# Rotary embedding in a two-block transformer kernel: the swap of halves as a VectorE shuffle on paired columns instead of a TensorE product

## The chip, the core and the metric

The kernel runs on one core of a Trainium2 chip. The metric is the device time of one execution in microseconds; lower is better. TensorE (PE) multiplies, VectorE (DVE) and ScalarE (ACT) work elementwise, GpSimd (POOL) here only splits weights, and SyncE (SP) issues the loads of weights. Each engine takes its instructions in the order in which they are written and waits on semaphores for the others.

## The reference

A sequence of 512 positions with 1024 features goes through two transformer stacks of two layers each, in fp32. Every layer has attention of several kinds and a gated feed-forward part. What matters here is the rotary embedding, which stands in four kinds of attention: retention (first stack, both layers), sliding-window attention and MLA (second stack, layer 0), and dilated attention (second stack, layer 1):

```python
def rope(x, positions):
    dh = x.shape[-1]
    inv_freq = ROPE_THETA ** (-jnp.arange(0, dh, 2, dtype=jnp.float32) / dh)
    ang = positions.astype(jnp.float32)[..., None] * inv_freq
    c = jnp.cos(ang)[:, :, None, :]
    s = jnp.sin(ang)[:, :, None, :]
    x1, x2 = jnp.split(x.astype(jnp.float32), 2, axis=-1)
    return jnp.concatenate([x1 * c - x2 * s, x2 * c + x1 * s], axis=-1).astype(x.dtype)
```

Heads have 64 features (32 rotary ones in MLA). So each feature is multiplied by a cosine and added to its partner, half a head away, multiplied by a signed sine.

## The kernel before, in words

Activations lie with features on the 128 partitions and the 512 positions along the free axis: a tile is 128x512, two heads of 64. Weights stream from memory as 508 chunks of 128x1024, each the weights of one output tile. SP loads a chunk into one of two raw buffers (`w_raw`). GpSimd splits it with two instructions into `w_hi` (the value rounded to fp32r, L443) and `w_lo` (the rest, L445), in a ring of four slots: chunk c+4 is split when TensorE is done with chunk c. One linear tile is 24 matmuls of 128x512 (8 tiles of 128 inputs, times three products of high and low parts, `products`, L488).

The order is written out by hand as pieces. In attention, `schedule` runs a pipeline over tiles of 128 queries: S (scores, TensorE, L630, into one of two PSUM banks `pd`; VectorE adds the mask, takes the maximum and frees the bank, L187), N (ScalarE has taken the exponential; VectorE takes the reciprocal of the sum, L191, and scales the probabilities, L171), T (TensorE transposes them, L638; ScalarE copies), O (TensorE multiplies with the values, L649). Between them stand the pieces that prepare the next pair of heads. In dilated attention ("dil", eight pairs of heads) these are Cq, Ck, Rq, Cv, Rk, Tv: the three linear tiles, the two rotations, and the transposition of the values. Cq stands after S 1, Ck after S 2, Rq after S 3, Cv after S 4, Rk after S 5, Tv after S 6. Retention's Cq to Tv stand in the same way, for its first pair of heads in the neighbourhood attention ahead of it. Sliding-window attention ("swa") has Cq and Rq for each of four pairs and one rotated key tile ahead; MLA has one linear piece and two rotations (Rq, Rq2) for each of four pairs, and one rotated key ahead. That makes 38 rotations.

A rotation takes the linear tile, which ScalarE has copied to `qs`. `rot` (L551) multiplies `qs` on TensorE with a 128x128 permutation (`swap64`, `swap96`) into a `pd` bank, in fp32. `roped` on VectorE then has a product of `qs` with the cosines (SBUF and SBUF), a product of the bank with the signed sines (PSUM and SBUF), their sum, and, where the norm's root isn't folded into the tables, a product with the root:

```python
v.tensor_tensor(pair2[:, 0], qs[:, q % 2], rope[:, tables], ALU.mult).then_inc(dc, 1)
c = n.at("dc", n.take("dc"))
i = full_d(False)
v.tensor_tensor(pair2[:, 1], pd[i % RD][:, :], rope[:, tables + 1], ALU.mult).then_inc(pd_done, 1)
```

Behind each linear tile of values, VectorE also multiplies ScalarE's copy by the norm's root (`late_scale`, tile `work`). The program starts with SP's loads of parameters and of five constant matrices; VectorE waits for them before it lets ScalarE go on (`const_in`, then `set_up`).

Of the kernel before, what the change touches and what calls it, by code (L numbers as in the profile page):

```python
# [15 lines left out]
P = 128  # L16
# [14 lines left out]
DELTA = S + MAX_REACH  # L31
EPS = 1e-6
# [40 lines left out]
NCHUNK = 2 * chunk_counts()[0] + chunk_counts()[1] + chunk_counts()[2]  # L73

# [64 lines left out]
class InOrder:  # L139
# [37 lines left out]
    def tensor_copy(self, *args):  # L177
        self.wait()
        return Signalled(self.vector.tensor_copy(*args), self)

# [133 lines left out]
def build(nc, dram):  # L314
    ctx = ExitStack()
    with ctx:
# [24 lines left out]
        mats = sb("mats", [P, 5, P])  # L341
        ident, blockones, ones, swap64, swap96 = (mats[:, k] for k in range(5))
        par = sb("par", [P, NCOL])
        epst = sb("epst", [P, 2])
# [64 lines left out]

        def col(name, k=0):  # L410
            return par[:, COLS[name] + k:COLS[name] + k + 1]
# [4 lines left out]
        @block.sync  # L416
        def _(sp):
            sp.dma_start(par[:], dram["par"]).then_inc(const_in, 16)
            sp.dma_start(mats[:], dram["mats"]).then_inc(const_in, 16)
            for k in range(KT):  # L420
                sp.dma_start(x[:, k], dram["x"][:, k]).then_inc(x_in[k], 16)
            for j in range(RR):
                sp.dma_start(raw[:, j], dram["w"][j]).then_inc(loaded[j], 16)
            sp.dma_start(rope[:, 0:2], dram["rope1"]).then_inc(rope_in, 16)
# [10 lines left out]
        @block.gpsimd  # L435
        def _(pool):
            def split(i, j, first):
# [10 lines left out]
            for j in range(RW):  # L448
                split(0, j, True)
            with pool.Fori(1, NCHUNK // RW) as i:  # L450
                for j in range(RW):
                    split(i, j, False)
# [5 lines left out]
        def _(pe):  # L458
# [87 lines left out]
            def rot(mat):  # L546
                i = n.take("qk_full")
                bank = bank_d()
                pe.wait_ge(pa_done, n.at("pa_done", n.qs_item[i % 2]))
                n.take("pd_full")  # L550
                mm(bank[:, :], mat, qs[:, i % 2], start=True, stop=True).then_inc(pd_full, 1)  # L551

            n.qs_item = [0, 0]
            n.qs_n = 0

            def note_qs():
                n.qs_item[n.qs_n % 2] = n.n["pa_done"] - 1
                n.qs_n += 1

            def piece(ph, p, what):  # L560
                if what in ("Cq", "Ck"):
                    linear(bank_a()).then_inc(cdone, 1)
                    if ph.kind != "cross":
                        note_qs()
# [8 lines left out]
                elif what in ("Rq", "Rk", "Rq2"):  # L573
                    rot(swap96 if ph.kind == "mla" else swap64)
# [16 lines left out]
                elif what == "Cm":  # L591
                    s = next_chunk()
                    for j in range(2):
                        ins = linear(bank_a(), H, 3, 0, slot=s, w_0=3 * j)
                        note_qs()
# [180 lines left out]
            def memory(ph):  # L776
# [6 lines left out]
                for what, m in memory_steps(ph.pairs):  # L783
# [19 lines left out]
                    elif what == "K":  # L803
                        linear(bank_a(), MN, width=MEM).then_inc(cdone, 1)
                        if ph.kind == "mem":
                            note_qs()
                        else:
                            n.take("kcopy")
# [36 lines left out]
            note_qs()  # L845
            rot(swap64)
# [4 lines left out]
            note_qs()  # L851
            rot(swap96)
# [496 lines left out]
        def _(dve):  # L1349
# [104 lines left out]
            def roped(out, rows, tables, width=S, with_root=True):  # L1454
# [3 lines left out]
                v.tensor_tensor(pair2[:, 0], qs[:, q % 2], rope[:, tables], ALU.mult).then_inc(dc, 1)  # L1458
                c = n.at("dc", n.take("dc"))
                i = full_d(False)  # L1460
                v.tensor_tensor(pair2[:, 1], pd[i % RD][:, :], rope[:, tables + 1], ALU.mult).then_inc(pd_done, 1)
                dve.wait_ge(dc, c)
                dve.wait_ge(pd_done, n.at("pd_done", i))
# [328 lines left out]
            dve.wait_ge(const_in, 16 * 2)  # L1792
# [14 lines left out]
            def angles(which):  # L1807
# [11 lines left out]
                chain(v.tensor_scalar(mrg[:, 5], mrg[:, 4], col("inv64" if which == 0 else "inv96"), None, ALU.mult))  # L1819
# [20 lines left out]
            dve.wait_ge(rope_in, 16)  # L1840
# [293 lines left out]
```

## Time and profile before

| | |
|---|---|
| times of three runs | 3743.36 us median, 3739.09 to 3751.61 |
| profiled execution, from the first to the last instruction | 3740.9 us |
| mean granted TensorE clock | 0.925 of full speed |
| busy: PE, DVE, ACT, POOL | 3376.3, 1683.3, 766.3, 1828.4 us |
| chain of work that ended last | PE 74%, DVE 17%, ACT 4%, issue 3% |

The profiled execution has no run time of its own beside its span; the span lies 2.5 us below the median of the three runs and inside their range. A busy time is the sum of an engine's instructions; the chain is followed back from the last instruction, at each step to what released it. Of the two, the chain says what a change is worth, and it differs from stage to stage: the feed-forward parts are TensorE throughout, the attention parts change hands every few microseconds.

### The profile page before, as it was taken

How to read it: one execution, taken by the hardware profiler on the slowest of the kernel's cores; microseconds unless marked ns; L12 is line 12 of the kernel's file. 1: busy time of each engine (PE TensorE's matmuls, PEld its weight loads, DVE VectorE, ACT ScalarE, POOL GpSimd, SP SyncE). 2: the span in 40 equal slices, each digit the busy share in tenths (PEclk: the TensorE clock that was granted, in tenths of full speed). 3: DMA queues.
4: the chain of work that ended last, by engine and by line, in shares of the span. 5: the costliest groups of instructions: out<-in, count | busy, mean ns of one | idle time of the engine just before them, and what ended most of it. 6: DMA issues, size and time to landing. Idle time of an engine off the chain costs nothing.

```text
span 3740.9 us, 45117 instructions
## 1 busy us (share of the span) xinstructions
PE 3376.3 (90%) x14188; PEld 2569.3 (69%) x14188; DVE 1683.3 (45%) x2422; ACT 766.3 (20%) x1562; POOL 1828.4 (49%) x1020
## 2 busy tenths in 40 slices
PE   4888999999878989998897978989998999989998
PEld 3554787888655468787785555768886666768886
DVE  5445336322555352453426444763226544653224
ACT  3321112100233211110102334231002233231001
POOL 4123565666532166665565120736666322446664
PEclk7788999999978799999998688989999999899999
DMA  3011223222221022222222010212222111222222
GB/s 139 29 40 54 83 96 106 96 96 96 84 74 34 28 85 96 93 96 80 89 91 74 23 59 12 99 62 96 96 97 94 47 46 40 73 71 94 98 99 85
DMA packets 78350, 285.00 MB, mean 76 GB/s; under 512 B 8688, under 2 KB 9200, under 8 KB 77424
## 3 DMA queue, kind: packets, MB, share of 16 engines
q1 hardware_dynamic: 74736, 269.41, 21.2%
q10 hardware_dynamic: 3456, 13.50, 1.0%
q8 instruction: 97, 1.59, 0.2%
q14 instruction: 61, 0.50, 0.0%
HBM read 280.78 MB, written 2.10 MB: 76 GB/s over the span
## 4 chain that ended last, share of the span: by engine, by line
PE 74%; DVE 17%; ACT 4%; issue 3%; DVEq 1%; DMA 0%; ACTq 0%; SPq 0%
PE pa L488 34%; PE pd L488 30%; PE po L649 3%; PE pd L630 3%; DVE work L167 2%; DVE qs L167 2%; DVE b_lo L167 2%; PE pa L638 1%; DVE h_lo L167 1%; ACT work L163 1%; PE po L682 1%; PE pd L668 1%; DVE pair L167 1%; DVE work L171 1%; DVE work L187 1%
## 5 line engine op out<-in xcount | busy, mean ns | idle before, releaser
L443 POOL TENSOR_SCALAR w_hi<-w_raw 128x1024 fp32r<-128x1024 f32 x508 | 552.4, 1087 | 1840.0 <-PE pa L488 1162.8
L445 POOL TENSOR_TENSOR w_lo<-w_raw,w_hi 128x1024 fp32r<-128x1024 f32 x508 | 1276.7, 2513 | 42.4
L488 PE MATMUL pa<-h_hi,w_hi 128*128 128x512 f32 x1888 | 770.4, 408 | 56.7 <-issue 52.9
L488 PE MATMUL pa<-h_lo,w_hi 128*128 128x512 f32 x1888 | 754.0, 399 | 0.0
L488 PE MATMUL pa<-h_hi,w_lo 128*128 128x512 f32 x1888 | 751.8, 398 | 0.0
L488 PE MATMUL pd<-b_hi,w_hi 128*128 128x512 f32 x1152 | 464.0, 403 | 68.5 <-DVE x_res L167 45.5
L488 PEld LDWEIGHTS pa<-h_hi,w_hi 128*128 128x128 f32 x1888 | 366.9, 194 | 166.6 <-issue 77.8
L488 PE MATMUL pd<-b_lo,w_hi 128*128 128x512 f32 x1152 | 457.2, 397 | 0.0
L488 PE MATMUL pd<-b_hi,w_lo 128*128 128x512 f32 x1152 | 456.5, 396 | 0.0
L488 PEld LDWEIGHTS pa<-h_hi,w_lo 128*128 128x128 f32 x1888 | 365.9, 194 | 79.4
L488 PEld LDWEIGHTS pa<-h_lo,w_hi 128*128 128x128 f32 x1888 | 366.6, 194 | 78.1 <-issue 3.0
L488 PEld LDWEIGHTS pd<-b_hi,w_hi 128*128 128x128 f32 x1152 | 221.7, 192 | 136.4 <-issue 33.6
L163 ACT ACTIVATE work<-work 128x512 f32<-128x512 f32 x161 | 102.0, 634 | 1020.6 <-DVE work L167 1019.8
L167 DVE TENSOR_TENSOR b_lo<-t,b_hi 128x512 f32 (+2 forms) x160 | 222.2, 1389 | 119.4 <-ACT b_hi L163 116.2
L488 PE MATMUL pd<-h_lo,w_hi 128*128 128x512 f32 x704 | 273.9, 389 | 0.0
L488 PE MATMUL pd<-h_hi,w_lo 128*128 128x512 f32 x704 | 273.9, 389 | 0.0
L488 PE MATMUL pd<-h_hi,w_hi 128*128 128x512 f32 x704 | 273.9, 389 | 0.0
L167 DVE TENSOR_TENSOR work<-pa,rx 128x512 f32<-128x512 f32 x156 | 107.9, 692 | 368.3 <-PE pa L488 366.3
L488 PEld LDWEIGHTS pd<-b_hi,w_lo 128*128 128x128 f32 x1152 | 221.4, 192 | 47.7
L488 PEld LDWEIGHTS pd<-b_lo,w_hi 128*128 128x128 f32 x1152 | 221.9, 193 | 45.0
L630 PE MATMUL pd<-kbuf,qbuf 64*128 64x128 f32 (+3 forms) x448 | 192.8, 521 | 58.0 <-DVEq L153 16.2
L167 DVE TENSOR_TENSOR t<-pd,work 128x512 f32<-128x512 f32 x88 | 60.9, 692 | 408.6 <-PE pd L488 405.5
(153 smaller groups left out, 3558.1 us busy)
## 6 DMA issues: line engine op xcount, KB each, us to landing
w_raw<-in_w SPq DMA_DIRECT2D x508, 512.0 KB, 3.2
mrg<-in_mem ACTq DMA_DIRECT2D x4, 1024.0 KB, 4.8
mrg<-in_nabias ACTq DMA_DIRECT2D x2, 2048.0 KB, 9.0
x_res<-in_x SPq DMA_DIRECT2D x8, 256.0 KB, 5.2
out_y<-mrg ACTq DMA_DIRECT2D x8, 256.0 KB, 2.1
mrg<-in_count ACTq DMA_DIRECT2D x2, 512.0 KB, 3.5
kbuf<-in_delta ACTq DMA_DIRECT2D x2, 448.0 KB, 7.9
rope<-in_rope SPq DMA_DIRECT2D x1, 512.0 KB, 11.6
```

Of the source, the lines that this page charges most:

```text
L163: return Signalled(self.scalar.activation(*args, **kw), self)
L167: return Signalled(self.vector.tensor_tensor(*args), self)
L171: return Signalled(self.vector.tensor_scalar(*args), self)
L187: return Signalled(self.vector.tensor_tensor_reduce(*args), self)
L443: nc.gpsimd.tensor_scalar(w_hi[:, j], raw[:, j % RR], 1.0, 1.0, ALU.mult, ALU.mult).then_inc(rounded, 1)
L445: nc.gpsimd.tensor_tensor(w_lo[:, j], raw[:, j % RR], w_hi[:, j].bitcast(F32), ALU.subtract)\
L488: ins = mm(out, a, b, start=(first and k == 0 and e == 0), stop=(last and k == k_n - 1 and e == 2))
L630: mm(bank[:, 0:kn * P], lhs, keys[:, c0:c0 + kn * P], start=True, stop=True)\
L638: ins = nc.tensor.transpose(bank[:, k * P:k * P + P], pr[:, g % 3, k * P:k * P + P], ident)
L649: ins = mm(bank[ph.out_rows(j), P * i:P * i + P], ph.values(vbuf, p, j, kt), pt[:, g % 2, k * P:k * P + P], start=(k == 0), stop=(k == kn ...
L668: mm(bank[:, :], kbuf[r, p % 2, P * i:P * i + P], qbuf[r, p % 2], start=True, stop=True)\
L682: mm(po[p % 2][HD * j:HD * j + HD, :], vbuf[:, (p % 2) * 512 + i * P + HD * j: (p % 2) * 512 + i * P + HD * j + HD], sm[:, (a - 1) % 2], s ...
```

## The change

The permutation on TensorE is gone, and with it its PSUM bank and the two matrices. VectorE has a shuffle in its place (`stream_shuffle`), which moves rows inside groups of 32 partitions. Partners 32 partitions apart are out of its reach, so the heads of 64 are stored in pairs: feature i and feature i+32 lie on neighbouring partitions. GpSimd makes this order while it splits: for 29 chunks (the queries and keys of retention, swa and dil) both of its instructions read `w_raw` through a pattern in which neighbouring elements lie 32 elements (128 bytes) apart, and write in order. MLA's partners are 16 partitions apart and need no pairing. The tables of cosines and the frequencies are loaded in the same order. GpSimd's one loop becomes loops and written-out stretches, since the 29 chunks differ.

```diff
+NEXT = [i ^ 1 for i in range(32)]
+SWAP = [i ^ 16 for i in range(32)]
...
+    ret = {l * block1 + 12 + 4 * p + k for l in range(2) for p in range(2) for k in range(2)}
+    swa = {2 * block1 + k for k in (0, 2, 3, 4, 5)}
+    dil = {2 * block1 + even + 3 * p + k for p in range(8) for k in range(2)}
...
-            sp.dma_start(mats[:], dram["mats"]).then_inc(const_in, 16)
+            sp.dma_start(mats[:], dram["mats"][:, 0:3]).then_inc(const_in, 16)
+            for h in range(2):
+                sp.dma_start(inv64[HD * h:HD * h + HD], by_pairs(dram["par"][:, COLS["inv64"]:COLS["inv64"] + 1], h),
+                             allow_slow_non_contiguous=True).then_inc(const_in, 16)
...
-                nc.gpsimd.tensor_scalar(w_hi[:, j], raw[:, j % RR], 1.0, 1.0, ALU.mult, ALU.mult).then_inc(rounded, 1)
+                src, hi, lo = raw[:, j % RR], w_hi[:, j], w_lo[:, j]
+                if paired:
+                    src = src.rearrange("p (h f i) -> p h i f", f=2, i=32)
+                    hi, lo = (w.rearrange("p (h i f) -> p h i f", f=2, i=32) for w in (hi, lo))
+                nc.gpsimd.tensor_scalar(hi, src, 1.0, 1.0, ALU.mult, ALU.mult).then_inc(rounded, 1)
...
-                nc.gpsimd.tensor_tensor(w_lo[:, j], raw[:, j % RR], w_hi[:, j].bitcast(F32), ALU.subtract)\
-                    .then_inc(wsplit, 1)
+                nc.gpsimd.tensor_tensor(lo, src, hi.bitcast(F32), ALU.subtract).then_inc(wsplit, 1)
...
-                mm(bank[:, :], mat, qs[:, i % 2], start=True, stop=True).then_inc(pd_full, 1)
...
-                v.tensor_tensor(pair2[:, 0], qs[:, q % 2], rope[:, tables], ALU.mult).then_inc(dc, 1)
...
-                v.tensor_tensor(pair2[:, 1], pd[i % RD][:, :], rope[:, tables + 1], ALU.mult).then_inc(pd_done, 1)
...
+                chain(v.tensor_tensor(pair2[:, 0], qs[:, q % 2], rope[:, tables], ALU.mult))
+                chain(v.stream_shuffle(pair2[:, 1], qs[:, q % 2], SWAP if tables else NEXT))
+                chain(v.tensor_tensor(pair2[:, 1], pair2[:, 1], rope[:, tables + 1], ALU.mult))
```

Two places show the moved instructions. The first is TensorE in dilated attention, third pair of heads, from the end of the linear tile Ck to the start of Cv. Before (L638 transposes, L649 multiplies with values, L630 makes scores, L551 is the permutation):

```order
L638 MATMUL pa2<-mats,work 128x128
L649 MATMUL po0<-work,vbuf 64x128 x4
L630 MATMUL pd1<-kbuf,qbuf 128x512
L551 MATMUL pd0<-qs,mats 128x512
L638 MATMUL pa3<-mats,work 128x128 x2
L649 MATMUL po1<-work,vbuf 64x128
L630 MATMUL pd1<-kbuf,qbuf 128x128
L488 MATMUL pa0<-h_hi,w_hi 128x512
```

The same place now (the lines are L661, L672, L653 and L528 in the changed file):

```order
L661 MATMUL pa2<-mats,work 128x128
L672 MATMUL po0<-work,vbuf 64x128 x4
L653 MATMUL pd1<-kbuf,qbuf 128x512
L661 MATMUL pa3<-mats,work 128x128 x2
L672 MATMUL po1<-work,vbuf 64x128
L653 MATMUL pd0<-kbuf,qbuf 128x128
L528 MATMUL pa0<-h_hi,w_hi 128x512
```

The scores ahead of Cv, which had to wait for the bank of the scores just before them (`pd1`, two items back), now take `pd0`, which VectorE has read long before.

The second place is VectorE in the same pair, from the scaling of Cv's values (`work<-work,rx`) to the keys' rotation (Rk) and the scores behind it. Before (L187 reads scores, L191 and L171 are N):

```order
L167 TENSOR_TENSOR work<-work,rx 128x512
L187 ISA work,nm<-pd0,tabs 128x256
L187 ISA nm 128x1
L191 RECIPROCAL rl<-ls 128x1
L171 TENSOR_SCALAR work<-work,rl 128x128
L167 TENSOR_TENSOR pair2<-qs,rope 128x512
L167 TENSOR_TENSOR pair2<-pd1,rope 128x512
L167 TENSOR_TENSOR kbuf<-pair2 128x512
L187 ISA work,nm<-pd0,tabs 128x384
```

The same place now:

```order
L182 TENSOR_TENSOR work<-work,rx 128x512
L206 ISA work,nm<-pd1,tabs 128x256
L206 ISA nm 128x1
L210 RECIPROCAL rl<-ls 128x1
L186 TENSOR_SCALAR work<-work,rl 128x128
L182 TENSOR_TENSOR pair2<-qs,rope 128x512
L198 STREAM_SHUFFLE pair2<-qs 128x512
L182 TENSOR_TENSOR pair2<-pair2,rope 128x512
L182 TENSOR_TENSOR kbuf<-pair2 128x512
L206 ISA work,nm<-pd0,tabs 128x384
```

VectorE has one instruction more, and the product with the sines reads two SBUF tiles where it read PSUM and SBUF.

## Rows read from the trace of the kernel before

**Rows 1.** The page: busy time and share by engine; the chain by engine.

```profile
PE 3376.3 (90%) x14188; PEld 2569.3 (69%) x14188; DVE 1683.3 (45%) x2422; ACT 766.3 (20%) x1562; POOL 1828.4 (49%) x1020
PE 74%; DVE 17%; ACT 4%; issue 3%; DVEq 1%; DMA 0%; ACTq 0%; SPq 0%
```

**Rows 2.** The permutation's line L551: ns min/median/max, first and last start.

```profile
L551 PE MATMUL pd<-qs,mats x76: 590/594/1222, 221.6 to 3163.1; 128*128 128x512 f32 x76
```

**Rows 3.** Dilated attention in the timeline: start, length, instruction [idle before <-releaser].

```profile
2963.13 1.12 PE L551 MATMUL pd<-qs,mats 128*128 128x512 f32 x2
...
2966.15 0.48 PE L630 MATMUL pd<-kbuf,qbuf 64*128 64x128 f32 x2 [1.31 <-DVE nm L187]
...
2972.50 1.04 POOL L443 TENSOR_SCALAR w_hi<-w_raw 128x1024 fp32r<-128x1024 f32 x1 [7.80 <-PE pa L488]
...
2972.97 1.11 DVE L167 TENSOR_TENSOR work<-work,rx 128x512 f32<-128x512 f32 x1 [1.92 <-ACT work L163]
...
2973.63 2.66 POOL L445 TENSOR_TENSOR w_lo<-w_raw,w_hi 128x1024 fp32r<-128x1024 f32 x1
...
2975.16 1.22 DVE L171 TENSOR_SCALAR work<-work,rl 128x128 f32<-128x128 f32 x1
...
2976.48 0.69 DVE L167 TENSOR_TENSOR pair<-qs,rope 128x512 f32<-128x512 f32 x1
...
2977.28 0.69 DVE L167 TENSOR_TENSOR pair<-pd,rope 128x512 f32<-128x512 f32 x1
...
2980.50 0.41 PE L638 MATMUL pa<-mats,work 128*128 128x128 f32 x2 [0.77 <-DVE work L171]
...
2985.10 0.29 DVE L171 TENSOR_SCALAR work<-work,rl 128x128 f32<-128x128 f32 x1
```

**Rows 4.** VectorE's instructions on tile pair: ns min/median/max.

```profile
L167 DVE TENSOR_TENSOR pair<-qs,rope x38: 691/693/2646, 226.0 to 3165.2; 128x512 f32<-128x512 f32 x38
L167 DVE TENSOR_TENSOR pair<-pd,rope x38: 691/692/693, 226.8 to 3166.0; 128x512 f32<-128x512 f32 x38
```

**Rows 5.** Groups of instructions by line: GpSimd's split; busy us, mean ns.

```profile
L445 POOL TENSOR_TENSOR w_lo<-w_raw,w_hi 128x1024 fp32r<-128x1024 f32 x508 | 1276.7, 2513 | 42.4
...
L443 POOL TENSOR_SCALAR w_hi<-w_raw 128x1024 fp32r<-128x1024 f32 x508 | 552.4, 1087 | 1840.0 <-PE pa L488 1162.8 <-PE pd L488 604.2 <-PEq L819 51.5
```

**Rows 6.** The chain in retention, first layer: one of four permutations.

```profile
270.92 1.06 PE pd L551 x2
```

**Rows 7.** MLA in the timeline: Rq2 and what waits behind it.

```profile
2271.45 0.30 PEld L551 LDWEIGHTS pd<-qs,mats 128*128 128x128 f32 x2 [1.10 <-DVE nm L187]
...
2276.21 0.49 PE L630 MATMUL pd<-kbuf,qbuf 96*128 96x128 f32 x2 [0.63 <-DVE qbuf L167]
...
2278.07 0.87 PE L638 MATMUL pa<-mats,work 128*128 128x128 f32 x3 [1.36 <-DVE work L171]
```

**Rows 8.** The start of swa in the timeline: the norm's root, the key's permutation, the values.

```profile
2020.08 2.73 DVE L175 SCALAR_TENSOR_TENSOR pair<-rx,pair 128x512 f32<-128x512 f32 x1 [7.45 <-ACT rx L163]
...
2020.91 1.10 PE L551 MATMUL pd<-qs,mats 128*128 128x512 f32 x2 [2.32 <-ACT qs L163]
...
2029.73 1.11 DVE L167 TENSOR_TENSOR work<-work,rx 128x512 f32<-128x512 f32 x1 [1.77 <-ACT work L163]
```

**Rows 9.** The last linear tiles ahead of dilated attention in the timeline.

```profile
2874.17 2.70 DVE L171 TENSOR_SCALAR t<-x_res,par 128x512 f32 x1 [0.27 <-DVE x_res L167]
```

**Rows 10.** The chain in dilated attention: the linear tile Cq of three pairs.

```profile
2947.59 5.67 PE pa L488 x24
...
2984.14 5.69 PE pa L488 x24
...
3021.94 7.39 PE pa L488 x24
```

**Rows 11.** L551 in 20 us around the slower Cq: PE, PEld busy, granted clock, DMA, GB/s.

```profile
3020.00:3040.00 20.00, 0.79 (x2) 0.30 (x2) 0.86 0.09 27
```

**Rows 12.** The chain at the program's start.

```profile
1.20 2.96 DMA mats<-in_mats
```

More of the change, by code:

```diff
@@ L73, with paired_chunks @@
 NCHUNK = 2 * chunk_counts()[0] + chunk_counts()[1] + chunk_counts()[2]
+def paired_chunks():
+    block1, even, _ = chunk_counts()
+    ret = {l * block1 + 12 + 4 * p + k for l in range(2) for p in range(2) for k in range(2)}
+    swa = {2 * block1 + k for k in (0, 2, 3, 4, 5)}
+    dil = {2 * block1 + even + 3 * p + k for p in range(8) for k in range(2)}
+    return ret | swa | dil
+PAIRED = paired_chunks()
 CREDIT = {"pa_done": RA, "pd_done": RD, "sq_used": 2, "acc_part": 2, "qk_full": 2, "e_full": 0, "pv_done": 2}
@@ L179, in tensor_copy, with stream_shuffle @@
         return Signalled(self.vector.tensor_copy(*args), self)
+    def stream_shuffle(self, *args):
+        self.wait()
+        return Signalled(self.vector.stream_shuffle(*args), self)
     def tensor_reduce(self, *args, **kw):
@@ L340, in build @@
         rope = sb("rope", [P, 4, S])
-        mats = sb("mats", [P, 5, P])
-        ident, blockones, ones, swap64, swap96 = (mats[:, k] for k in range(5))
+        mats = sb("mats", [P, 3, P])
+        ident, blockones, ones = (mats[:, k] for k in range(3))
         par = sb("par", [P, NCOL])
+        inv64 = sb("inv64", [P, 1])
         epst = sb("epst", [P, 2])
@@ L408, in build, with by_pairs @@
         block = ctx.enter_context(nc.Block())
+        def by_pairs(table, h):
+            return table[HD * h:HD * h + HD].rearrange("(f i) n -> i f n", f=2)
         def col(name, k=0):
@@ L423, in _ @@
                 sp.dma_start(raw[:, j], dram["w"][j]).then_inc(loaded[j], 16)
-            sp.dma_start(rope[:, 0:2], dram["rope1"]).then_inc(rope_in, 16)
+            for h in range(2):
+                sp.dma_start(rope[HD * h:HD * h + HD, 0:2], by_pairs(dram["rope1"].rearrange("p t s -> p (t s)"), h))\
+                  .then_inc(rope_in, 16)
             with sp.Fori(1, NCHUNK // RR) as i:
@@ L436, in _, with split @@
         def _(pool):
-            def split(i, j, first):
+            def split(i, j, first, paired=False):
                 pool.wait_ge(loaded[j % RR], (i * (RW // RR) + j // RR + 1) * 16)
@@ L442, in split @@
                 pool.sem_inc(turn, 1)
-                nc.gpsimd.tensor_scalar(w_hi[:, j], raw[:, j % RR], 1.0, 1.0, ALU.mult, ALU.mult).then_inc(rounded, 1)
-                pool.wait_ge(rounded, i * RW + j + 1)
-                nc.gpsimd.tensor_tensor(w_lo[:, j], raw[:, j % RR], w_hi[:, j].bitcast(F32), ALU.subtract)\
-                    .then_inc(wsplit, 1)
[L448 to L452, printed above, removed]
+                src, hi, lo = raw[:, j % RR], w_hi[:, j], w_lo[:, j]
[3 more added lines that the diff above has]
+                nc.gpsimd.tensor_scalar(hi, src, 1.0, 1.0, ALU.mult, ALU.mult).then_inc(rounded, 1)
+                pool.wait_ge(rounded, i * RW + j + 1)
+                nc.gpsimd.tensor_tensor(lo, src, hi.bitcast(F32), ALU.subtract).then_inc(wsplit, 1)
+            c = 0
+            while c < NCHUNK:
+                run = 0
+                while c % RW == 0 and c >= RW and c + run < NCHUNK and not PAIRED & set(range(c + run, c + run + RW)):
+                    run += RW
+                if run > RW:
+                    with pool.Fori(c // RW, (c + run) // RW) as i:
+                        for j in range(RW):
+                            split(i, j, False)
+                    c += run
+                else:
+                    split(c // RW, c % RW, c < RW, c in PAIRED)
+                    c += 1
         @block.tensor
@@ L573, in piece @@
                 elif what in ("Rq", "Rk", "Rq2"):
-                    rot(swap96 if ph.kind == "mla" else swap64)
+                    n.take("qk_full")
                 elif what in ("Nq", "Nk"):
@@ L844, in _ @@
             linear(bank_a()).then_inc(cdone, 1)
-            note_qs()
-            rot(swap64)
+            n.take("qk_full")
             piece(Phase("dil", 1, 0), 0, "Cv")
@@ L850, in _ @@
             linear(bank_a()).then_inc(cdone, 1)
-            note_qs()
-            rot(swap96)
+            n.take("qk_full")
             square_sum(3, ones)
@@ L1818, in angles @@
                     chain(v.tensor_copy(mrg[:, 4], rope[:, 3].bitcast(I32)))
-                chain(v.tensor_scalar(mrg[:, 5], mrg[:, 4], col("inv64" if which == 0 else "inv96"), None, ALU.mult))
+                chain(v.tensor_scalar(mrg[:, 5], mrg[:, 4], inv64[:, 0:1] if which == 0 else col("inv96"), None, ALU.mult))
                 for is_sin in range(2):
```

25 lines of the change are left out of this document (3 added, 22 removed).

## The prediction

> **What bounds the kernel now.** I read the page first. TensorE is busy 90% of the span and has 74% of the chain that ended last; VectorE is busy 45% but has 17% of the chain [rows 1]. So there are stages in which VectorE decides, and the question is whether the 38 rotations stand in those. The page says that GpSimd is busy 49%; it is not on the chain. Then the permutation's own line: 76 matmuls (two passes for each of 38 products), 0.59 us each at full clock [rows 2], 1.12 us for a product [rows 3]. TensorE loses 38 x 1.1 = 42 us of work. This is an upper bound: it is a gain only where TensorE is what the others wait for.
>
> Then the timeline of one steady pair in dilated attention [rows 3]. The reader is to see three things. Ahead of the linear tile Cv, TensorE makes the permutation and then waits 1.31 us more for VectorE to free the bank. Behind Cv it is VectorE that leads: the transposition at 2980.50 waited 0.77 us for it. And VectorE itself is held up by GpSimd: the scaling of Cv's values takes 1.11 us instead of 0.69 beside the first splitting instruction, whose end at 2973.54 it outlasts by 0.54; a scaling of 128 columns takes 1.22 us beside the second, and 0.29 without one. So an instruction of one engine waits for the end of the other's. The tile's list says which [rows 4]: the product from two SBUF tiles is 0.69 us as a rule and 2.65 at worst, the one from PSUM and SBUF never leaves 0.69.
>
> **The change, part by part.**
>
> *TensorE, retention.* The permutations stand on the chain, 1.06 us each with neighbours of TensorE's on both sides [rows 6]; there are two in each of two layers, and VectorE's longer rotation lies beside a linear tile of 5.7 us. 4 x 1.06 = -4 us. The other four, in neighbourhood attention, follow the pattern of dilated attention below, without and with GpSimd's cost about -1 to +1 a layer; I take 0.
>
> *VectorE.* One more instruction of 128x512 for each rotation. The trace has no shuffle. Its nearest rows are the 0.69 us of an elementwise instruction of this shape, and 0.80 from one start to the next, 2976.48 to 2977.28 [rows 3]; I take 0.80. Below, nothing excludes half of that; above, one as much held up as the worst two-tile product takes 2.65 [rows 4], but with one input I expect no such hold-up. The product with the sines now has two SBUF inputs, so it can be held up where it could not before. The Trainium skill (VectorE: DVE Perf Modes, The perf-mode tier table) gives about 2400 ns for a shuffle of 2048 elements at one element a cycle; by that, as an estimate, 512 elements take some 0.8 us, and the sum would hardly differ. No run here shows it yet.
>
> *VectorE, MLA and swa.* In MLA TensorE waits for VectorE at Rq2's start (1.10 us), for its end (0.63), and for the next scaled probabilities (1.36) [rows 7]: VectorE works without a gap there, and two shuffles lie on the path of each of three pairs, 3 x 2 x 0.80 = +5 us. Swa's four query rotations are alike, 4 x 0.80 = +3. The permutations that go away here waited for VectorE themselves, so they give nothing back.
>
> *GpSimd.* 29 chunks are read in steps of 128 bytes. A split is now 1.09 + 2.51 = 3.60 us [rows 5]. No row has such a read. Below: nothing, 3.6. Above: each read costs what one more input word costs, the difference of the two rows, 1.42 us, in both instructions: 2.5 + 3.9 = 6.4. I take the middle, 1.8 + 3.2 = 5.0, since the second input of the second instruction stays in order. The Trainium skill (GPSIMD Engine Reference, Performance pitfalls for Q7 kernels) says that reading SBUF in steps of over 8 bytes costs about 2.9 cycles an element instead of 1.9; that would be, as an estimate, 0.85 us more for each of the two and 5.3 for a chunk, +2 us on my sum. The trace of before has no such read to weigh it by. TensorE doesn't starve: a chunk is split four ahead. What it costs is VectorE's hold-ups.
>
> *Dilated attention.* With the product and the wait for the bank gone, Cv starts and ends 1.12 + 1.31 = 2.4 us earlier, and so does the split behind it, at 2970.07 instead of 2972.50. That chunk (the queries two pairs ahead) is a paired one. VectorE has 1.92 us idle ahead of its scaling at 2972.97; Rq's shuffle takes 0.80 of that, so the scaling comes at 2971.85. With splits as now, the second instruction runs from 2971.2 to 2973.7, and the scaling ends at 2974.3 (before: 2974.08): all is eaten. The next scaling is then free, 1.22 - 0.29 = 0.9 earlier, and Rk's shuffle costs 0.80: about 0. With 1.8 + 3.2 the first instruction ends at 2971.87, just as the scaling comes. If the scaling goes first, the second split runs to 2975.7, the next scaling ends there (-0.6), and the shuffle brings +0.2. If the split goes first, the scaling ends at 2975.75 (+1.7), the next is free (-0.9), and it is +1.5. I take 0.9 for each of seven pairs, +6. With 2.5 + 3.9 it is +1.5 each, +10. The first pair has both rotations in VectorE's row with GpSimd beside them: 2 x 0.80 and some hold-up, +2.
>
> *Start of swa.* TensorE waited 2.32 us for ScalarE's copy ahead of the permutation [rows 8]; Cv now follows at once. But its scaling at 2029.73 hangs on the norm's root, which is held up by a split already (2.73 us instead of 0.69), and on the key's rotation. The chunks split here are paired ones: two longer splits of +1.4 us each against 1.77 of slack gained, and the shuffle: +2, from +1 with splits as now to +4.
>
> *Ahead of swa and dil.* Three paired chunks each are split beside the last linear tiles of the feed-forward part, where VectorE is as late as TensorE and a scaling is held up to 2.70 us [rows 9]. At 0.7 each (the second instruction's growth) +4; 0 to +8.
>
> *Clock.* Cq takes 5.69 us in most pairs and 7.39 in two of eight [rows 10]; the granted clock of that stretch is 0.86 [rows 11], a mixture of its two levels. What went before were TensorE's waits behind Cv. These grow, as TensorE has less to do and VectorE more. One or two more such pairs: +2; 0 to +8.
>
> *The start.* VectorE waits for four loads instead of two. The matrices landed 2.96 us after their issue [rows 12]; two small loads behind them, on the same queue: +1, and the smaller matrices give back less. The wider load of tables has time until retention.
>
> Sum: -4 + 0 + 5 + 3 + 6 + 2 + 2 + 4 + 2 + 1 = +21 us. The profiled execution has 3740.9 us; the runs' median is 2.5 higher, so 3743.4 + 21 = 3764.
>
> **The rivals.**
>
> *The splits cost nothing more.* Then the terms are -4 + 0 + 5 + 3 + 0 + 2 + 1 + 0 + 0 + 1 = +8, 3751. For it: the read pattern is the instruction's own affair, and the second instruction is slow already. Against it: half the words per step are of no use.
>
> *TensorE's time comes back (faster).* The page's 90% against VectorE's 45% [rows 1] speaks for it. It holds if VectorE's rotation of the keys no longer decides when the transposition at 2980.50 starts, that is, if the shuffle takes less than the 0.77 us that TensorE waits there plus what comes free. Then Rk's product goes too, 1.1 us in each of eight pairs, -9, the shuffles in MLA and swa are partly covered, +3, retention stays at -4, and where Cv starts earlier in swa and neighbourhood attention -5: -15, 3728. Against it: TensorE waits at this place already, and the change adds to what it waits for.
>
> *The splits are far longer,* 3.5 + 5 us or more. Then the scaling behind Cv passes ahead of the second instruction and the next one waits for it, to 2978.7, +2.3 and the shuffle, +3 a pair: 7 x 3 = +21, and ahead of swa and dil 6 x 2 = +12, the start of swa +6, the rest as forecast (-4 + 0 + 5 + 3 + 4 + 2 + 1): +50, 3793.
>
> **Chances and range.** The forecast has 0.52, with a range of its own from 3749 to 3779; splits at no cost 0.23; TensorE's time back 0.12; far longer splits 0.13. About 0.3%, 11 us, is what a measurement tells from no change. Slower by more: 0.42 of the forecast, 0.03 of the second case and all of the last, 0.58. Within: 0.10 + 0.20 = 0.30. Faster: 0.12. The range for 8 in 10 reaches from 3735, which leaves out most of the faster case, to 3798, which takes in half of the longest splits and more.
>
> **What would show it.** Right: shuffles of 0.69 us; paired splits of some 1.8 and 3.2 us; retention shorter by 2 us a layer; MLA longer by 5; behind Cv in dilated attention TensorE waits longer than 0.77 us for VectorE, and its pairs take over 36.6 us on average (from 2947.59 to 2984.14 now [rows 10]); the scaling of Cv's values starts about a microsecond earlier and ends no earlier. Wrong: splits as short as before; a shuffle that is held up like a two-tile product; a VectorE that is idle behind Cv, with TensorE never waiting; a clock that falls in no pair or in every one.

## The result and the profile after

The changed kernel takes 3782.97 us (median of four runs, 3780.02 to 3788.88) where the kernel before takes 3744.37 (four runs, 3739.09 to 3751.61): ratio 1.0105, 95% interval 1.0089 to 1.0121. It is 38.6 us slower; the forecast was 20.6. The profiled execution took 3780.02 us, its span is 3778.2, 37.3 longer than before.

The page of the changed kernel, busy time by engine and the chain by engine, as in [rows 1]:

```profile
PE 3379.9 (89%) x14112; PEld 2576.3 (68%) x14112; DVE 1735.3 (46%) x2498; ACT 766.2 (20%) x1562; POOL 1840.6 (49%) x1020
PE 71%; DVE 20%; ACT 4%; issue 3%; DVEq 1%; DMA 0%; ACTq 0%; SPq 0%
```

TensorE has 76 matmuls fewer and is still busy 3.6 us longer: what is left runs at a lower clock (mean granted 0.913, before 0.925). VectorE is busy 52 us longer and has 3 points more of the chain.

To see where the 37 us went I compare the start of the same instruction in both traces: the ACTIVATEs of ScalarE stand in one order in all these kernels, 1309 of them, and number 589 (counted from 0), for instance, starts at 1990.01 us before and at 1986.62 now. Five of them, which start at 1990.01, 2242.16, 2334.40, 2886.05 and 3191.38 us in the kernel before, bound these stages (us from one to the next):

| stage (ACTIVATE numbers) | before | after | difference |
|---|---|---|---|
| up to the end of the second layer, about (to 589) | 1990.0 | 1986.6 | -3.4 |
| start of swa, and swa (589 to 747) | 252.2 | 257.5 | +5.4 |
| MLA (747 to 821) | 92.2 | 100.5 | +8.2 |
| cross attention and feed-forward part (821 to 984) | 551.7 | 552.3 | +0.6 |
| dilated attention (984 to 1151) | 305.3 | 334.2 | +28.9 |
| the rest, to the end of the span | 549.5 | 547.1 | -2.4 |

Dilated attention is three quarters of the loss. Its Cq in the chain, two pairs of heads and the Ck between (start, length, instruction; compare [rows 10]):

```profile
3004.51 7.55 PE pa L528 x24
3014.14 5.67 PE pa L528 x24
3045.25 7.67 PE pa L528 x24
```

What a fall of the clock costs can be read from one Ck to the next. These three, in the kernel before, enclose one pair with a slow Cq (at 3021.94 in [rows 10]) and one without:

```profile
2991.90 5.69 PE pa L488 x24
3031.41 5.69 PE pa L488 x24
3068.00 5.69 PE pa L488 x24
```

The pair with the fall takes 39.5 us, the other 36.6: a fall costs 2.9 us. All the later pairs of the changed kernel take 40.7 to 41.1 us: 1.3 us more than a pair before whose clock fell too, 4.2 more than one whose clock held.

Of the seven Cq tiles inside dilated attention, three took over 6.5 us before (the two of the prediction, and the first at 2913.12, 7.22 us, which I had not counted with them); all seven do now. The prediction had named a clock that falls in every pair as a sign that it was wrong. The granted clock of the stage fell from 0.95 to 0.82:

```profile
2897.00:3231.00 334.00, 304.60 (x1189) 205.34 (x1188) 166.40 (x361) 93.61 (x230) 90.49 (x48) 0.82 0.11 38
```

(The columns are busy time of PE, PEld, DVE, ACT and POOL, granted clock, DMA share, GB/s.) The timeline behind Cv, which answers to [rows 3]:

```profile
3028.99 1.26 POOL L476 TENSOR_SCALAR w_hi<-w_raw 128x1024 fp32r<-128x1024 f32 x1 [5.52 <-issue]
...
3030.34 2.67 POOL L478 TENSOR_TENSOR w_lo<-w_raw,w_hi 128x1024 fp32r<-128x1024 f32 x1
3030.68 0.63 PE L661 MATMUL pa<-mats,work 128*128 128x128 f32 x4 [0.34 <-DVE work L186]
3030.79 2.76 DVE L182 TENSOR_TENSOR work<-work,rx 128x512 f32<-128x512 f32 x1 [0.26 <-ACT work L178]
...
3033.61 0.66 PE L608 MATMUL pa<-mats,work 128*128 128x128 f32 x4 [0.48 <-DVE work L182]
...
3034.62 0.28 DVE L186 TENSOR_SCALAR work<-work,rl 128x128 f32<-128x128 f32 x1
...
3035.05 0.30 PE L661 MATMUL pa<-mats,work 128*128 128x128 f32 x1 [0.79 <-DVE work L186]
3035.58 1.83 PE L672 MATMUL po<-work,vbuf 128*64 128x128 f32 x8 [0.23 <-ACT work L178]
...
3035.84 0.72 DVE L198 STREAM_SHUFFLE pair<-qs 128x512 f32<-128x512 f32 x1
3036.67 0.69 DVE L182 TENSOR_TENSOR pair<-pair,rope 128x512 f32<-128x512 f32 x1
3037.34 2.07 PE L653 MATMUL pd<-kbuf,qbuf 64*128 64x512 f32 x2
```

Three things are to be seen. The scaling of Cv's values now lies beside GpSimd's second splitting instruction in its whole length and takes 2.76 us (1.11 before, when it lay beside the first). In exchange the next scaling (0.28, before 1.22) is free. And TensorE, which had run without a gap through the permutation, now waits 0.34, 0.48, 0.79 and 0.23 us in a row; the eight multiplications with values and the scores behind these waits run at the lower of its two levels: the scores of 512 columns take 2.07 us, and the same two matmuls took 1.12 before:

```profile
2978.61 1.12 PE L630 MATMUL pd<-kbuf,qbuf 64*128 64x512 f32 x2
```

So it is not Cq alone that is slow, but everything from here to Cq's middle.

Measured from Ck's end, in the pair that ended its Ck at 2961.02 before and the one that ended it at 3019.81 now (the chain of waits): the keys' rotation ends 17.78 and 18.40 us later, +0.6; Cq starts 23.12 and 25.44 us later, +2.3; Cq ends 28.81 and 33.11 us later, +4.3. The forecast for a pair was +0.9 on VectorE's row, and that is nearly what VectorE lost. The other 3.7 us are mostly the clock.

The stage has an eighth such place, which no Cq shows: from the start of the last Ck to the end of the stage (ACTIVATE 1151) it took 47.3 us before and takes 53.5 now, and behind the last Cv the granted clock is 0.64 where it was 0.86.

The shuffle itself and the splits, over the whole run (ns min/median/max, first and last start), and two unpaired splitting instructions:

```profile
L198 DVE STREAM_SHUFFLE pair<-qs x38: 721/728/746, 230.4 to 3199.0; 128x512 f32<-128x512 f32 x38
```

```profile
3060.85 1.04 POOL L476 TENSOR_SCALAR w_hi<-w_raw 128x1024 fp32r<-128x1024 f32 x1 [3.74 <-issue]
...
3061.98 2.35 POOL L478 TENSOR_TENSOR w_lo<-w_raw,w_hi 128x1024 fp32r<-128x1024 f32 x1
```

The paired split above takes 1.26 + 2.67 = 3.9 us, this unpaired one 1.04 + 2.35 = 3.4. Over all 29 paired chunks and the 479 others the medians are 1.26 and 2.67 against 1.06 and 2.40: the order costs half a microsecond, not the 1.4 that I took.

### The profile page after: what moved, and what is told of

It is laid out like the page before. It is cut to its first block, busy times and chain, and to the rows that moved or that the text cites. A ratio compares the mean times of both kernels' runs of the same rounds, so it can differ in the third digit from the quotient of the medians.

```text
span 3778.2 us, 44900 instructions
## 1 busy us (share of the span) xinstructions
PE 3379.9 (89%) x14112; PEld 2576.3 (68%) x14112; DVE 1735.3 (46%) x2498; ACT 766.2 (20%) x1562; POOL 1840.6 (49%) x1020
## 4 chain that ended last, share of the span: by engine, by line
PE 71%; DVE 20%; ACT 4%; issue 3%; DVEq 1%; DMA 0%; ACTq 0%; SPq 0%
PE pa L528 32%; PE pd L528 29%; PE po L672 3%; PE pd L653 3%; DVE work L182 2%; DVE pair L182 2%; DVE qs L182 2%; DVE b_lo L182 2%; PE pa L661 1%; DVE h_lo L182 1%; ACT work L178 1%; DVE work L206 1%; DVE work L186 1%; PE po L705 1%; PE pd L691 1%
## 5 line engine op out<-in xcount | busy, mean ns | idle before, releaser
L528 PE MATMUL pa<-h_hi,w_hi 128*128 128x512 f32 x1888 | 774.3, 410 | 59.4 <-issue 29.1
L528 PE MATMUL pa<-h_lo,w_hi 128*128 128x512 f32 x1888 | 756.7, 401 | 0.0
L528 PE MATMUL pa<-h_hi,w_lo 128*128 128x512 f32 x1888 | 754.4, 400 | 0.0
L528 PE MATMUL pd<-b_hi,w_hi 128*128 128x512 f32 x1152 | 462.8, 402 | 69.7 <-DVE x_res L182 46.4
L528 PEld LDWEIGHTS pa<-h_hi,w_hi 128*128 128x128 f32 x1888 | 369.0, 195 | 171.2 <-issue 83.2
L528 PE MATMUL pd<-b_lo,w_hi 128*128 128x512 f32 x1152 | 455.0, 395 | 0.0
L528 PE MATMUL pd<-b_hi,w_lo 128*128 128x512 f32 x1152 | 454.4, 394 | 0.0
L528 PEld LDWEIGHTS pa<-h_lo,w_hi 128*128 128x128 f32 x1888 | 369.3, 196 | 78.7 <-issue 2.8
L528 PEld LDWEIGHTS pa<-h_hi,w_lo 128*128 128x128 f32 x1888 | 367.6, 195 | 80.2
L528 PEld LDWEIGHTS pd<-b_hi,w_hi 128*128 128x128 f32 x1152 | 220.3, 191 | 137.7 <-issue 47.8
L528 PE MATMUL pd<-h_hi,w_lo 128*128 128x512 f32 x704 | 273.9, 389 | 0.0
L528 PE MATMUL pd<-h_lo,w_hi 128*128 128x512 f32 x704 | 273.9, 389 | 0.0
L528 PE MATMUL pd<-h_hi,w_hi 128*128 128x512 f32 x704 | 273.9, 389 | 0.0
L653 PE MATMUL pd<-kbuf,qbuf 64*128 64x128 f32 (+3 forms) x448 | 208.0, 558 | 52.2 <-DVE qbuf L182 17.8
L528 PEld LDWEIGHTS pd<-b_hi,w_lo 128*128 128x128 f32 x1152 | 220.2, 191 | 47.6
L528 PEld LDWEIGHTS pd<-b_lo,w_hi 128*128 128x128 f32 x1152 | 220.8, 192 | 44.6
```

The source lines that it names most:

```text
L528: ins = mm(out, a, b, start=(first and k == 0 and e == 0), stop=(last and k == k_n - 1 and e == 2))
L653: mm(bank[:, 0:kn * P], lhs, keys[:, c0:c0 + kn * P], start=True, stop=True)\
```

## The experiments

Two questions: what lets the clock fall, and what the three new costs (the missing product, the shuffle, the paired read) are worth each. In the table of each set "slow Cq" counts, of the seven Cq of dilated attention in the profiled execution, those over 6.5 us; the stages are those of the table above, and times within a kernel are compared by them: the part between MLA and dilated attention takes 546 or 552 us in one execution or another of the kernels with the edits, whatever the edit. Each count and each stage is read from one execution. In dilated attention they repeat where kernels have the same instructions there: 317.5 and 318.0 us in e5 and e6, 291.3 to 291.7 in e12, e13 and e14, with the same counts. The kernel before took between 3741.2 and 3744.4 us (medians) in the five sets of runs.

**Filler, order, shuffle.** *e1_fill1* and *e2_fill2* put one or two products of no use where the permutation stood in dilated attention; *e3_nopair* leaves out the paired order, *e4_noshuf* leaves out the swap of halves.

```diff
                 elif what in ("Rq", "Rk", "Rq2"):
                     n.take("qk_full")
+                    if ph.kind in ("dil",):
+                        filler(1)        # e2: filler(2)
...
-                    split(c // RW, c % RW, c < RW, c in PAIRED)
+                    split(c // RW, c % RW, c < RW, False)                          # e3
...
-                chain(v.stream_shuffle(pair2[:, 1], qs[:, q % 2], SWAP if tables else NEXT))
-                chain(v.tensor_tensor(pair2[:, 1], pair2[:, 1], rope[:, tables + 1], ALU.mult))
+                chain(v.tensor_tensor(pair2[:, 1], qs[:, q % 2], rope[:, tables + 1], ALU.mult))  # e4
```

> The changed kernel, with a product whose result is overwritten at each of the 16 places in dilated attention where the permutation stood (the same 512 columns of the identity, into the bank that the next transposition fills). Theory A (the clock: TensorE has less to do between VectorE's steps behind Cv, its granted clock falls there in every pair, and the small products and the next Cq run slow): Cq is back at 5.7 us in most pairs instead of 7.3 to 7.9, dilated attention is shorter by 5 or 6 pairs x 3.5 us = about 20 us, 3763 us in all. Theory B (VectorE's longer row, the shuffle and the held-up scaling of Cv's values, makes the pairs longer and with them the clock fall): the filler changes nothing that TensorE waits for, Cq stays at 7.3 us and more, 3783 us or a few more.

> As the first, with two such products at each place (2.2 us of TensorE's time at full clock). Theory A: the clock holds in all eight pairs, 8 x 3.7 = about 30 us less than the changed kernel, 3753 us, or up to 8 us more than that where two products outlast the waits. Theory B: TensorE is only busier, 3783 us or up to 18 us more.

> The changed kernel with every chunk split in the order in which it lies, so that GpSimd reads no steps of 128 bytes (the columns are then not in pairs, and the rotary swap takes the wrong halves). The forecast's terms for GpSimd (6 in dilated attention, 2 at the start of swa, 4 ahead of swa and dilated attention): 3771 us. Theory A, with splits that the trace after shows only 0.1 to 0.5 us longer: the held-up scaling of Cv's values stays near 2.7 us, the clock falls as before, 3780 us within 4.

> The changed kernel without the shuffle: the product with the sines reads the queries as they are (the swap of halves is left out). Theory A: the clock still falls in nearly every pair of dilated attention, since TensorE has no more to do; what goes is 0.8 us for two rotations a pair in dilated attention (8 x 0.6 = 5 us by the row that was measured), 5 in MLA and 3 in swa: about 3770 us. Theory B: VectorE's row is that of before or shorter, the clock holds, dilated attention is back: 28 us there and 8 elsewhere, 3747 us.

| kernel | median us | range | ratio to before, 95% | swa | MLA | dilated attention | slow Cq |
|---|---|---|---|---|---|---|---|
| before | 3743.2 | 3731.6 to 3746.3 | | 252.2 | 92.2 | 305.3 | 3 |
| after | 3783.0 | 3780.0 to 3788.9 | 1.0089 to 1.0121 | 257.5 | 100.5 | 334.2 | 7 |
| e1_fill1 | 3782.1 | 3779.2 to 3784.2 | 1.0091 to 1.0125 | 257.3 | 100.5 | 334.6 | 7 |
| e2_fill2 | 3768.4 | 3765.8 to 3777.3 | 1.0050 to 1.0084 | 257.6 | 100.4 | 326.5 | 5 |
| e3_nopair | 3774.0 | 3770.5 to 3775.6 | 1.0064 to 1.0098 | 254.4 | 100.4 | 334.9 | 7 |
| e4_noshuf | 3757.5 | 3750.9 to 3762.5 | 1.0023 to 1.0061 | 251.3 | 96.3 | 325.1 | 7 |

e1 missed: with the old product's work given back to TensorE the clock still falls in every pair. e4 missed for theory B: without the shuffle it falls in every pair too. Neither the missing product nor the shuffle is needed for it, given what all these kernels share. What they share is in their timelines: the scaling of Cv's values takes 2.92 us in the pair that I read in e1 and in e4 alike. In e2, whose two products ahead of Cv push Cv back to its old place beside VectorE's row, it takes 1.33, and the clock holds in two pairs. (That is weak evidence for a link: the scaling is 1.11 or 1.33 in seven of e2's eight pairs, and the clock still falls in five of seven.) So a third theory, C: without the product (and the wait for a bank that came with it) Cv ends 2.4 us earlier, and the split that follows Cv falls on VectorE's scalings. e3 bears on GpSimd's price: 9 us of the median, of the stages only swa (3.1 us), and even that isn't clear, since swa also differs by 3.4 us between the kernel before and e7 below, which leaves swa as it is. In dilated attention the order of the read costs nothing. e4 gives the shuffle's price in the changed kernel: 25.5 us of the median, of the stages 9.1 in dilated attention, 6.2 in swa and 4.2 in MLA.

**The split a tile later.** In dilated attention, the chunk that replaces Cv is split when the next Cq is done; VectorE is nearly idle then. The same edit is made to the kernel before.

```diff
+LATE = {398 + 3 * p for p in range(8)}   # e6: | set(range(284, 304))
...
-                    pool.wait_ge(cdone, (i - 1) * RW + j + 1)
+                    pool.wait_ge(cdone, (i - 1) * RW + j + 1 + late)
```

> The changed kernel; in dilated attention the chunk that takes the place of a Cv chunk is split when the next Cq is done, not right behind Cv (one more linear tile in the same wait). Theory C (without the product Cv ends 2.4 us earlier, the split behind it starts beside two of VectorE's scalings and holds both up, 0.97 and 2.23 us longer than the 0.49 and 0.69 they take alone, and TensorE, which waits for VectorE there, loses its clock): the two scalings take 0.49 and 0.69, VectorE's row is 2 to 3 us shorter in each of seven pairs, and where the clock holds then, Cq is back at 5.7: 3783 - 7 x (2.5 + 2.5) = 3748 us. Theory A (the missing product alone lets the clock fall): the row is shorter, Cq stays at 7 us and more: 3783 - 7 x 2 = 3768 us. If the hold-ups lie beside other work: 3783 us.

> As e5_late, and the 20 chunks split in sliding-window and latent attention wait for one more linear tile too. Theory C: part of the 14 us that these two stages lost comes back as well, 5 us less than e5_late. Otherwise: as e5_late, within 3 us.

> The kernel before (with its product) and the later split in dilated attention. Theory C: the hold-ups of 0.42 and 0.93 us a pair go, 7 x 1.3 = 9 us, and the two pairs with a slow Cq may go too, 7 us: 3743 - 9 to 16 = 3727 to 3734 us. If the hold-ups lie beside TensorE's own work there: 3743 us within 3.

> e5_late with one product more at each place where the permutation stood (16 of them, the result overwritten). Theory A: the clock holds now in all pairs, 7 x 3 us less than e5_late. Theory C: e5_late holds it already, so nothing to gain: as e5_late, or up to 8 us more.

| kernel | median us | range | ratio to before, 95% | swa | MLA | dilated attention | slow Cq |
|---|---|---|---|---|---|---|---|
| e5_late | 3762.7 | 3754.4 to 3775.9 | 1.0040 to 1.0082 | 257.3 | 100.5 | 317.5 | 7 |
| e6_late_all | 3765.4 | 3761.7 to 3770.7 | 1.0043 to 1.0085 | 254.1 | 100.4 | 318.0 | 7 |
| e7_before_late | 3725.7 | 3724.8 to 3731.8 | 0.9945 to 0.9989 | 248.8 | 92.3 | 291.0 | 1 |
| e8_late_fill | 3757.8 | 3751.4 to 3772.1 | 1.0022 to 1.0052 | 257.6 | 100.5 | 314.3 | 6 |

The eight scalings of Cv's values in dilated attention (ns min/median/max), in the kernel before, in the changed one and in e5_late:

```profile
L167 DVE TENSOR_TENSOR work<-work,rx x8: 1115/1115/1336, 2905.7 to 3161.7; 128x512 f32<-128x512 f32 x8
```

```profile
L182 DVE TENSOR_TENSOR work<-work,rx x8: 692/2719/2909, 2919.5 to 3194.3; 128x512 f32<-128x512 f32 x8
```

```profile
L183 DVE TENSOR_TENSOR work<-work,rx x8: 691/692/693, 2908.2 to 3171.2; 128x512 f32<-128x512 f32 x8
```

The hold-up is gone, and 16.7 us of dilated attention with it. That half of theory C is shown. The other half is not: the clock falls in all seven pairs of e5 still, and in six of e8. The kernel before gains as well, 17.8 us of the median: 14.3 in dilated attention, where only the first Cq stays slow, and 3.4 in swa, which the edit doesn't touch. It beats both kernels. e6 gives nothing over e5 that the medians show, where 5 us were expected; its swa is 3.2 us shorter.

**Product and shuffle, apart, under the late split.** *e9_late_noshuf* is e5 without shuffle, *e10_before_late_shuf* is e7 with a shuffle whose result is overwritten. *e11_late_t5* and *e12_late_fill_t5* add a product of no use in the wait behind Cv, to e5 and to e8. That wait, in e5:

```profile
3022.15 0.41 PE L662 MATMUL pa<-mats,work 128*128 128x128 f32 x2 [1.90 <-DVE work L187]
```

```diff
+                chain(v.stream_shuffle(pair2[:, 1], qs[:, q % 2], [i ^ 16 for i in range(32)]))   # e10
...
                         base[p, a] = n.n["pa_done"] - 1
+                        if ph.kind == "dil" and a == 5:                                           # e11, e12
+                            mm(bank[:, 0:384], ident, mats[:].rearrange("p a b -> p (a b)"), start=True, stop=True)
+                            mm(bank[:, 384:512], ident, ident, start=True, stop=True)
                         pe.wait_ge(n_full, n.at("n_full", g))
```

> e5_late without the shuffle (the product with the sines reads the queries as they are; the swap of halves is left out): VectorE's row in dilated attention is as short as in e7_before_late, and only TensorE's product is missing there. Theory A (the missing product alone lets the clock fall): Cq still takes 7 us or more in most pairs of dilated attention. Theory D (the clock falls only by both, the missing product and the shuffle's longer row): Cq is at 5.7 in most pairs, and dilated attention is as short as in e7_before_late or shorter. In all, by A about 3763 - 25 (what the shuffle cost in e4_noshuf) = 3738 us, by D about 20 less, 3718.

> e7_before_late (product kept) with the shuffle as one more instruction of VectorE in every rotation, its result overwritten. Theory A: the product is there, the clock holds in most pairs, and dilated attention is 7 x 2 x 0.8 = 11 us longer than in e7_before_late at most; in MLA and sliding-window attention 5 and 3 to 6: about 3742 us. Theory B (VectorE's longer row lets the clock fall): Cq at 7 us and more in most pairs, 7 x 3.5 = 24 us more, 3766 us.

> e5_late with one product of 512 columns of the identity (overwritten) in the wait of 1.90 us that TensorE has behind Cv in each pair of dilated attention, ahead of the transposition of two tiles. If TensorE's activity behind Cv sets the clock, it holds in more pairs; in each of those 3.5 us come back, 3763 - 7 x 3.5 = 3738 us if in all. If one product in the wait is too little, or the clock falls for another reason: 3763 us.

> e8_late_fill (a product at each place of the old one) and the one in the wait of 1.90 us as well. If activity behind Cv sets the clock, all pairs hold: Cq 5.7 us, 3763 - 24 = about 3739 us, up to 5 more where the products outlast the waits. Otherwise 3758 us as e8_late_fill.

| kernel | median us | range | ratio to before, 95% | swa | MLA | dilated attention | slow Cq |
|---|---|---|---|---|---|---|---|
| e9_late_noshuf | 3722.7 | 3721.8 to 3733.5 | 0.9927 to 0.9972 | 251.3 | 96.4 | 288.5 | 4 |
| e10_before_late_shuf | 3757.0 | 3751.6 to 3765.3 | 1.0028 to 1.0052 | 254.2 | 100.4 | 306.4 | 4 |
| e11_late_t5 | 3748.6 | 3739.4 to 3751.5 | 1.0002 to 1.0028 | 257.6 | 100.5 | 301.1 | 4 |
| e12_late_fill_t5 | 3737.1 | 3730.3 to 3742.1 | 0.9974 to 1.0002 | 257.6 | 100.5 | 291.7 | 1 |

With the splits out of the way the slow Cq of the profiled executions make a square: product and no shuffle 1 (e7), neither 4 (e9), both 4 (e10), shuffle and no product 7 (e5). Each of the two changes costs three pairs their clock; theories A and B each have half. And TensorE's activity is what the clock answers to, since work of no use in the wait brings it back, in three pairs (e11) and, with the filler at the old places, in all but the first (e12). Where the work is put matters: at the old places alone it brought the clock back in no pair (e1) and in one (e8).

In time the two changes are not alike. By the medians the shuffle costs 31.3 us with the product (e7 to e10) and 40.0 without it (e9 to e5); taking the product away returns 3.0 us without the shuffle and costs 5.7 with it (e5 and e9 also have the paired read, e7 and e10 not). So e9 is near theory D in time, 3722.7 us where D had 3718, though four of its pairs fell, and e10 lies between its two theories. What lies behind this is seen in the pairs, from one Ck to the next (us, without the first):

| kernel | product, shuffle | clock holds | clock falls |
|---|---|---|---|
| e7_before_late | product | 35.7 | |
| e9_late_noshuf | neither | 33.6 to 33.8 | 36.5 to 36.6 |
| e10_before_late_shuf | both | 36.0 to 36.1 | 39.0 to 39.3 |
| e11_late_t5 | shuffle | 35.3 to 35.6 | 38.2 to 38.6 |
| e5_late | shuffle | | 38.2 to 39.8 |

Where the clock holds, the missing product returns 2.0 us a pair, nearly its two times 1.12, and the shuffle then takes 1.7 to 2.0 of them, about two times its 0.83 (beside the product it takes 0.4). On top of that each fall costs 2.9 to 3.1 us inside a kernel. The stage in e12:

```profile
2898.00:3190.00 292.00, 281.18 (x1280) 196.40 (x1279) 151.67 (x362) 94.06 (x231) 86.13 (x46) 0.97 0.13 42
```

and in e5, at 0.86 of full clock:

```profile
2888.00:3206.00 318.00, 289.72 (x1190) 198.77 (x1189) 152.41 (x362) 93.99 (x232) 86.21 (x46) 0.86 0.11 39
```

With 90 matmul records more the stage is 25.8 us shorter, for six pairs that keep the clock, 4.3 us a pair; from e5 to e11 it is 16.4 for three, 5.5 a pair, and from e11 to e12 9.4 for three, 3.1 a pair. The larger figures hold the end of the stage as well: from the start of the last Ck, e5 takes 51.2 us, e11 47.3 and e12 46.0. I take 3 to 4 us for the price of one fall, and some 4 us, as an estimate from e5 and e11, for the fall at the end.

**MLA.** The stage lost 8.2 us where 5 were forecast. *e13_mla_fill1* and *e14_mla_fill2* are e12 with, respectively, one and two products of no use at the places of the permutation in MLA as well.

```diff
+                    if ph.kind in ("dil", "mla"):
+                        filler(1)        # e14: filler(2) in MLA
```

> e12_late_fill_t5 with one overwritten product also at each of the eight places of the permutation in latent attention (MLA), which takes 100.5 us in the changed kernel and in e12, 92.2 before, 96.3 without product and without shuffle, 100.4 with both. Theory A (the missing product costs there by the clock, granted 0.80 instead of 0.88): the clock is above 0.85 and the stage takes 96 to 97 us, 3733 us in all. Theory E (there the shuffle's place in VectorE's row sets the time, whatever TensorE does): 100 to 101 us, 3737 us or up to 4 more.

> As e13_mla_fill1 with two products at each of these places. Theory A: as e13 or up to 2 us less; theory E: the products outlast the waits, 101 to 108 us in the stage, 3738 to 3745 us in all.

e13 took 3737.8 us (3731.5 to 3746.6; 0.9983 to 1.0007), MLA 100.5 us. e14 took 3742.6 (3738.1 to 3744.0; 0.9995 to 1.0014); its MLA is 97.9, but swa is 260.2 instead of 257.6, since the first of the added products already run at its end, and the two stages together are as long as in e12, 358.1 us. So giving TensorE the work back returned nothing in sum. That does not decide between the theories: in e13 the granted clock stayed at 0.81, so theory A's condition was not met; in e14 it rose to 0.86 and MLA was 2.6 us shorter, which speaks for A, and its stage missed E's 101 to 108 us. Against A stands e10, where the clock is 0.85 and the stage takes 100.4 us. Not settled either is why the stage takes 96.3 us without product and without shuffle and 92.2 with the product: half of MLA's loss comes with the missing product (4.1 us), the other half with the shuffle, yet the shuffle beside the product costs all of it (e10, 100.4).

## Why the prediction was right and wrong

Direction and range were right; the size was half, and it was the clock's term that was mis-sized most. By its steps:

*Retention, -4.* The stretches with neighbourhood attention and retention in the two layers went from 144.7 to 143.3 us and from 78.7 to 76.7 (ACTIVATE 90 to 169 and 430 to 458): -3.4. Right in sum.

*The shuffle, 0.80.* 0.73 us, 0.83 from its start (3035.84) to the next instruction's (3036.67). Right. The estimate from the Trainium skill (VectorE: DVE Perf Modes, The perf-mode tier table), 0.8 us for 512 elements, agrees with that. Three of the 38 ran beside GpSimd in their whole length and were not held up.

*The paired split, 1.8 + 3.2.* Wrong: 1.26 + 2.67, near the lower bound. The Trainium skill (GPSIMD Engine Reference, Performance pitfalls for Q7 kernels) would have given, as an estimate, 0.85 us more an instruction for steps over 8 bytes; these steps of 128 bytes cost 0.20 and 0.28 in the medians, and the measurement decides. Of the 12 us forecast for GpSimd (6 in dilated attention, 2 at the start of swa, 4 ahead of swa and dilated attention), e3 returns 9 of the median; of the profiled stages only swa shows any, 3.1 us, and in dilated attention it is none. The 4 ahead of swa and of dilated attention didn't come.

*Swa, 3 + 2.* +5.4. Right in sum, by luck: without the shuffle the stage is 6.2 us shorter (e4), without the paired read up to 3.1 (e3), so up to 4 us came back that the forecast had at nothing.

*MLA, +5.* +8.2: too small. The shuffle's part is 4.2 us (e4). That the permutations which go away there "give nothing back" was wrong in sign: without them the stage is 4.1 us longer (96.3 against 92.2), and the reason is open.

*Dilated attention's row, 6 + 2.* The mechanism is the forecast's: Cv earlier, the split goes ahead of the scaling, the scaling ends later (2.72 instead of 1.11 us) and the next one is free, +0.6 at the keys' end. It came from the split's place and not from its length. In the pairs whose clock fell before and falls now it is 1.3 us a pair, against the 0.9 forecast. Over the stage it is 28.9 us less the clock's part below, so 9 to 13.

*The clock, +2, 0 to 8.* This is the step that failed: "One or two more such pairs: +2". It was four more (three to seven), and a fall costs 3 to 4 us, not the 1.7 by which the two lengths of Cq in [rows 10] differ, since the small products and scores ahead of Cq run slow as well. Four times 3 to 4 is 12 to 16 us, and the end of the stage, where the clock went from 0.86 to 0.64, adds some 4: 16 to 20 where I had put 2. The term's reason was right (TensorE has less to do and waits more); its size came from the two slow pairs that I saw, and I did not ask whether the other pairs would keep their clock. The experiments answer: under the late split, either the missing product or the shuffle alone costs three pairs their clock, both together six.

*The start, +1, and neighbourhood attention, 0.* No run shows the first: up to ACTIVATE 90 the kernels take 125.5 to 130.8 us, whatever the edit. The second is inside retention's stretches above.

*The rivals.* "The splits cost nothing more" was nearly right on the splits (half a microsecond) and would have forecast 3751: it had no clock. "TensorE's time comes back" fails at its own condition, and further than I thought: where no split collides and the clock holds, a pair gains 2.0 us by the missing product (e7 to e9) and loses 1.7 to 2.0 by the shuffle (e9 to e11). The shuffle eats what the product gave back, and the falls, swa and MLA come on top. "Far longer splits" came nearest in time, 3793, by a mechanism that did not happen.

## What to carry to other kernels

Where TensorE takes turns with VectorE, work taken off TensorE is not a gain in itself: look up the granted clock of the stage and how many of its repeats already run slow, count the price of a fall over everything that runs until the clock is back, and forecast for the case that all repeats fall. A background engine's place in time can be worth more than its speed: splitting one chunk in three a tile later, while VectorE is idle, makes the kernel before 17.8 us faster in the median (ratio 0.9945 to 0.9989, so 4 to 21 us); the changed kernel gains as much by it, 20.3 us, and stays slower, 3762.7 against 3725.7. Ask of a change that moves one engine earlier what it will now run beside.

## What the runs showed of the hardware

A strided read of four-byte elements in steps of 128 bytes costs GpSimd 0.20 us on 1.06 and 0.28 on 2.40 (medians). An elementwise VectorE instruction on two SBUF tiles that started beside GpSimd's second splitting instruction ended half a microsecond behind it, in seven of seven cases (2.43 to 2.91 us instead of 0.69); a shuffle of the same size was not held up in the three cases seen (0.72 to 0.74). TensorE can finish sooner with more to do: 291.7 us instead of 317.5 for the same stage with work of no use put in its waits, at a granted clock of 0.97 instead of 0.86.
